# Feed-forward gate and up: two-by-two blocks in seven products

## What was changed

It takes the gate and up weights of one block of 128 columns, with rows k and k + 4 (of eight blocks of 128 rows), as a matrix of two by two blocks, and the tokens as two halves of 256. From the fourth column block on (m from 3 to 21), in both feed-forward parts, each k of four takes seven block products of 256 tokens where eight were. VectorE makes three sums of weight blocks for every panel (`mixed`), which ScalarE and GpSimd split as a panel of its own; the panel they come from is split without its first block. Four sums of token blocks (`f_sum`) are made once for each k. The products land in four PSUM banks, of which VectorE and ScalarE make gate and up (`f_gate` and `f_up`).

```diff
+    p = [("f_open", f, k) for k in range(6)] + [("f_sum", f, 0), ("f_open", f, 6), ("f_open", f, 7)]
+    p += [("fac", n), ("f_sum", f, 1), ("f_extra", f), ("bc", n)]
+    p += [("f_up", f, 0, 0, 0), ("f_sum", f, 2), ("f_up", f, 0, 1, 1), ("f_sum", f, 3)]
...
+            elif m > 2:
+                wide += [("f_pair", f, m, k) for k in range(4)]
         if gi:
-            p += [("f_down", f, gi - 1, m) for m in range(8)]
+            wide += [("f_down", f, gi - 1, m) for m in range(8)]
+    due = {}
+    for n, s in enumerate(wide):
+        p.append(s)
+        if s[0] == "f_pair" and s[3] == 3:
+            m = s[2]
+            due[n + 1] = ("f_gate", f, m)
+            due[n + 2] = ("f_up", f, (m + 2) // 4, (m - 2) % 4, m)
+        if n in due:
+            p.append(due[n])
...
+        SH = nc.alloc_sbuf_tensor_at("SH", [128, 4, 4, T // 2], F32R, offset=acc_at)
+        SL = nc.alloc_sbuf_tensor_at("SL", [128, 4, 4, T // 2], F32R, offset=ar_at + 8 * T * 4)
...
+            def quad(tiles, k):
+                assert len(blocks) % PT == 0
+                stream.append(("part", len(blocks) // PT))
+                stream.append(("mixed", len(blocks) // PT))
+                mixes[len(stream) - 1] = len(mixes)
+                for r in (128 * k, 128 * k + 512):
+                    for name, l, cols in reversed(tiles):
+                        blocks.append((name, l, [(r, 1, 128)], cols))
+                return len(stream) - 2
+            def mm_part(o, p, c, xh, xl, first, new=False):
+                w, lo = WH[:, p % RS, c:c + 128], WL[:, p % RS, c:c + 128]
+                if new:
+                    e.wait_ge(*at("panel_hi", p))
+                z = mm(o, w, xh, first, False)
+                if new and p:
+                    z.then_inc(*up("panel_used", p - 1))
+                mm(o, w, xl, False, False)
+                if new:
+                    e.wait_ge(*at("panel_lo", p))
+                return mm(o, lo, xh, False, True)
...
                 elif kind == "f_up":
                     f, gi, j, m = i
-                    if m > 1:
-                        if m > 2:
-                            lin(("gate", f, m), ("gate", f, m), WG[f], 0, cc(128 * m), range(8))
+                    if m == 2:
                         lin(("up", f, m), ("up", f, m), WU[f], 0, cc(128 * m), range(8))
+                elif kind == "f_pair":
+                    f, m, k = i
+                    if k == 0:
+                        opened[kind] = [bank(w, f, m) for w in ("gate_sum", "up_sum", "u_two", "u_three")]
+                    if m == 3:
+                        e.wait_ge(*at("sum_lo", f, k))
+                    g, u, b, c = opened[kind]
+                    le, ri = slice(0, 256), slice(256, 512)
+                    s = lambda j: (SH[:, k, j, :], SL[:, k, j, :])
+                    h = lambda k, t: (HH[:, k, t], HL[:, k, t])
+                    p = quad([(WG[f], 0, cc(128 * m)), (WU[f], 0, cc(128 * m))], k)
+                    mm_part(b[:, le], p, 128, *h(k, le), k == 0, True)
+                    mm_part(g[:, le], p, 384, *h(k + 4, le), k == 0)
+                    mm_part(u[:, le], p, 256, *s(3), k == 0)
+                    mm_part(u[:, ri], p + 1, 0, *s(0), False, True)
+                    mm_part(c[:, le], p + 1, 128, *s(2), k == 0)
+                    mm_part(b[:, ri], p + 1, 256, *s(1), False)
+                    z = mm_part(g[:, ri], p + 1, 384, *h(k + 4, ri), False)
+                    if k == 3:
+                        z.then_inc(*up("mm", "pair", f, m))
...
@@ VectorE, the three sums of weight blocks of a panel
+                    if part == "mixed":
+                        b, t = RAW[:, r % RR, :], mix_tile(p)
+                        e.wait_ge(*at(f"raw{r % RR}", r))
+                        if mixes[p] > 2:
+                            e.wait_ge(*at("panel_lo", before_mix[p]))
+                        tt(as4(t[:, 0:256]), b[:, 0:128].unsqueeze(1).to_broadcast([128, 2, 128]), as4(b[:, 128:384]),
+                           SUB).then_inc(*up("mix_one", p))
+                        e.wait_ge(*at("mix_one", p))
+                        tt(t[:, 256:384], b[:, 256:384], t[:, 0:128], SUB).then_inc(*up("mix_two", p))
+                        e.wait_ge(*at("mix_two", p))
+                        tt(t[:, 384:512], b[:, 384:512], t[:, 256:384], SUB).then_inc(*up("mixed", p))
...
@@ VectorE, the sums of token blocks
+                elif kind == "f_sum":
...
+                    ts(b, x1, w, None, MUL).then_inc(*up("sum_base", f, k))
...
+                    stt(o[:, 0], x2[:, 1], w4, b[:, 1], MUL, ADD).then_inc(*up("sum_one", f, k))
+                    tt(o[:, 2], b[:, 1], b[:, 0], SUB)
+                    tt(o[:, 1], o[:, 0], b[:, 0], SUB).then_inc(*up("sum_two", f, k))
+                    stt(o[:, 3], x2[:, 0], w4, o[:, 1], MUL, SUB).then_inc(*up("sum_four", f, k))
+                elif kind == "f_gate":
+                    e.wait_ge(*at("p_one", f, m))
+                    tt(joint[:, 3], two(psum("u_two", f, m))[:, 1], joint[:, 0], ADD).then_inc(*up("u_two", f, m))
+                    tt(joint[:, 2], two(psum("u_three", f, m))[:, 0], joint[:, 3], ADD).then_inc(*up("u_three", f, m))
+                    tt(joint[:, 1], two(psum("up_sum", f, m))[:, 1], joint[:, 3], ADD).then_inc(*up("u_four", f, m))
+                    tt(two(q), two(psum("gate_sum", f, m)), joint[:, 0:3:2], ADD).then_inc(*up("gate_sum", f, m))
+                    tt(q, q, RB, MUL).then_inc(*up("gate", f, m))
...
+                        tt(two(r), two(psum("up_sum", f, m)), joint[:, 1:3], ADD).then_inc(*up("up_sum", f, m))
+                        tt(r, r, RB, MUL).then_inc(*up("up", f, m))
...
@@ ScalarE
+                    c = 128 if part == "part" else 0
+                    act(WH[:, p % RS, c:], mix_tile(p) if part == "mixed" else RAW[:, r % RR, c:], ACT.Copy).then_inc(*up("panel_hi", p))
+                if kind == "f_sum":
+                    act(SH[:, k], summed_half(k), ACT.Copy).then_inc(*up("sum_hi", f, k))
+                elif kind == "f_gate":
+                    e.wait_ge(*at("mm", "pair", f, m))
+                    act(joint[:, 0], two(psum("u_two", f, m))[:, 0], ACT.Copy).then_inc(*up("p_one", f, m))
...
@@ GpSimd
+                    tt(WL[:, p % RS, c:], mix_tile(p) if part == "mixed" else RAW[:, r % RR, c:], f32(h), SUB).then_inc(*up("panel_lo", p))
+                elif kind == "f_sum":
+                    e.wait_ge(*at("sum_hi", f, k))
+                    tt(SL[:, k], summed_half(k), f32(SH[:, k]), SUB).then_inc(*up("sum_lo", f, k))
...
@@ the DMA queue of the weights: a buffer is free when its panel is split and its sums are made
+            def panel(r):
+                if r >= RR:
+                    p = spot[r - RR]
+                    e.wait_ge(*at("panel_lo", p))
+                    if stream[p][0] == "part":
+                        e.wait_ge(*at("mixed", p + 1))
+                e.dma_start(RAW[:, r % RR, :], wst[r]).then_inc(*land(f"raw{r % RR}", r))
```

More of the change, by code:

```diff
@@ L191, in plan_ffn @@
 def plan_ffn(f):
-    p = [("f_open", f, k) for k in range(8)]
     n = ("n1", "nff")[f]
-    p += [("fac", n), ("f_extra", f), ("bc", n)]
+    p = [("f_open", f, k) for k in range(6)] + [("f_sum", f, 0), ("f_open", f, 6), ("f_open", f, 7)]
+    p += [("fac", n), ("f_sum", f, 1), ("f_extra", f), ("bc", n)]
+    p += [("f_up", f, 0, 0, 0), ("f_sum", f, 2), ("f_up", f, 0, 1, 1), ("f_sum", f, 3)]
     tabs = [("tab", f, j) for j in range(1 if f else 3)]
+    wide = []
     for gi, g in enumerate(GROUPS):
[L197 to L200, removed]
-        if gi:
-            p += [("f_down", f, gi - 1, m) for m in range(8)]
+        for m in g:
+            if m == 2:
+                wide.append(("f_up", f, 1, 0, 2))
+            elif m > 2:
+                wide += [("f_pair", f, m, k) for k in range(4)]
+        if gi:
+            wide += [("f_down", f, gi - 1, m) for m in range(8)]
[8 more added lines that the diff above has]
+            p.append(due[n])
+        if s[0] == "f_down" and s[3] == 3 and tabs:
+            p.append(tabs.pop(0))
     return p + [("f_down", f, 5, m) for m in range(8)]
@@ L449 @@
         ("f_open", 1, 0), ("f_open", 1, 1), ("wo", 7), ("f_open", 1, 2), ("f_open", 1, 3), ("f_open", 1, 4), ("fac", "nff"), ("f_open", 1, 5),
-        ("f_open", 1, 6), ("f_open", 1, 7),
+        ("f_sum", 1, 0), ("f_open", 1, 6), ("f_open", 1, 7), ("f_sum", 1, 1),
     ],
@@ L590, in program @@
         AH, AL = sb("AH", [128, 8, T], F32R), sb("AL", [128, 8, T], F32R)
+        acc_at = -(-nc.sbuf_base // 32) * 32
         ACC = sb("ACC", [128, 8, T])
+        ar_at = -(-nc.sbuf_base // 32) * 32
         AR = sb("AR", [128, NSLOT, T])
+        SH = nc.alloc_sbuf_tensor_at("SH", [128, 4, 4, T // 2], F32R, offset=acc_at)
+        SL = nc.alloc_sbuf_tensor_at("SL", [128, 4, 4, T // 2], F32R, offset=ar_at + 8 * T * 4)
         RAW = sb("RAW", [128, RR, PT * 128])
@@ L626, in program @@
```

(147 more changed lines are left out.)

## The computation

```python
D_MODEL, SEQ, D_FF = 1024, 512, 2816

def _swiglu(h, wg, wu, wd):
    return (jax.nn.silu(h @ wg) * (h @ wu)) @ wd

x = x + 0.5 * _swiglu(_rms(x, ffn1_norm[l]), ffn1_w_gate[l], ffn1_w_up[l], ffn1_w_down[l])
...
x = x + 0.5 * _swiglu(_rms(x, ffn2_norm[l]), ffn2_w_gate[l], ffn2_w_up[l], ffn2_w_down[l])
x = _rms(x, final_norm[l])
```

## Where the time went without the edit

| | |
|---|---|
| median of 2 runs | 3111.11 us (3110.84 to 3111.39) |
| the profiled execution | 3109.54 us, span 3107.4 us |
| PE busy | 3067.1 us (99%), 15246 multiplications |
| VectorE, ScalarE, GpSimd busy | 1108.6, 1251.3, 1717.8 us |
| granted clock, mean | 0.998 |
| chain that ended last | PE 94%, DVE 4% |

### Its profile

One profiled execution on the slowest core, in us unless ns is written; L12 is line 12 of the kernel. 1 busy time (PEld: TensorE's weight loads), 2 busy tenths in 40 slices (PEclk: granted clock), 3 DMA queues, 4 the chain that ended last, 5 costly groups with the idle time before them and its releaser, 6 DMA issues.

```text
span 3107.4 us, 40589 instructions
## 1 busy us (share of the span) xinstructions
PE 3067.1 (99%) x15246; PEld 2508.0 (81%) x15246; DVE 1108.6 (36%) x2097; ACT 1251.3 (40%) x2270; POOL 1717.8 (55%) x1359
## 2 busy tenths in 40 slices
PE   9999999999999999999999999999999999999999
PEld 7888877878777788788888878878888887788887
DVE  4322321223666522223222576533112259321124
ACT  4323332233555535343223433335333457643334
POOL 5555655565555466455555623347555664665554
PEclk9999999999999999999999999999999999999999
DMA  5333322322222234233333311123333331233332
GB/s 161 104 95 96 102 71 85 92 85 75 78 69 71 74 103 123 78 93 97 96 99 99 88 55 55 49 62 92 98 95 102 99 92 52 75 96 98 95 104 90
DMA packets 149840, 275.24 MB, mean 89 GB/s; under 512 B 16528, under 2 KB 17808, under 8 KB 149520
## 3 DMA queue, kind: packets, MB, share of 16 engines
q1 hardware_dynamic: 149648, 272.66, 30.6%
HBM read 270.50 MB, written 2.10 MB: 88 GB/s over the span
## 4 chain that ended last, share of the span: by engine, by line
PE 94%; DVE 4%; issue 1%; ACT 1%; POOL 1%; DMA 0%; SPq 0%; DVEq 0%; ACTq 0%; POOLq 0%
PE PS L752 91%; PE PS L826 2%; PE PS L819 1%; DVE AR L1382 1%; DVE TMP L1388 0%; DVE TMP L1382 0%; DVE PS L1382 0%; POOL WL L2573 0%; DVE AR L1388 0%; DMA RAW<-in_wst 0%; ACT AR L2176 0%; DVE ACC L1388 0%; DVE TMP L1385 0%; POOL SM L2573 0%; DVE Z L1388 0%
## 5 line engine op out<-in xcount | busy, mean ns | idle before, releaser
L2573 POOL TENSOR_TENSOR WL<-RAW,WH 128x512 fp32r<-128x512 f32 x1002 | 1295.9, 1305 | 791.8 <-ACT WH L2176 791.0
L2176 ACT ACTIVATE WH<-RAW 128x512 fp32r<-128x512 f32 x1002 | 619.8, 628 | 998.0 <-PE PS L752 937.3
L752 PE MATMUL PS<-HH,WH 128*128 128x512 f32 x2264 | 892.1, 394 | 3.9 <-ACT AR L2176 2.6
L752 PE MATMUL PS<-HH,WL 128*128 128x512 f32 x2264 | 882.5, 390 | 1.6 <-POOL WL L2573 1.5
L752 PE MATMUL PS<-HL,WH 128*128 128x512 f32 x2264 | 881.4, 389 | 0.0
L752 PE MATMUL PS<-AH,WH 128*128 128x512 f32 (+1 forms) x1504 | 582.3, 387 | 2.3 <-DVE AL L1382 1.2
L752 PE MATMUL PS<-AL,WH 128*128 128x512 f32 (+1 forms) x1504 | 579.6, 385 | 3.2 <-DVE AL L1382 2.3
L752 PE MATMUL PS<-AH,WL 128*128 128x512 f32 (+1 forms) x1504 | 579.3, 385 | 0.0
L752 PEld LDWEIGHTS PS<-HH,WH 128*128 128x128 f32 x2264 | 425.4, 188 | 93.7 <-issue 6.0
L752 PEld LDWEIGHTS PS<-HH,WL 128*128 128x128 f32 x2264 | 424.9, 188 | 92.2 <-POOL WL L2573 2.4
L752 PEld LDWEIGHTS PS<-HL,WH 128*128 128x128 f32 x2264 | 425.5, 188 | 85.5 <-DVE HL L1388 0.2
(11 more groups left out here) (238 smaller groups left out, 2430.2 us busy)
## 6 DMA issues: line engine op xcount, KB each, us to landing
RAW<-in_wst SPq DMA_DIRECT2D x1002, 256.0 KB, 2.7
X<-in_x SPq DMA_DIRECT2D x8, 256.0 KB, 5.3
TMP<-in_p SPq DMA_DIRECT2D x8, 256.0 KB, 3.4
out<-X SPq DMA_DIRECT2D x8, 256.0 KB, 2.0
AR<-in_dm SPq DMA_DIRECT2D x1, 1024.0 KB, 6.4
AR<-in_mem SPq DMA_DIRECT2D x1, 1024.0 KB, 6.2
CST<-in_cst SPq DMA_DIRECT2D x1, 612.0 KB, 6.7
AR<-in_pos SPq DMA_DIRECT2D x2, 256.0 KB, 3.5
```

What stands on the lines that cost most here:

```text
L752: return e.matmul(o, l, r, start=a, stop=z, skip_group_check=True)
L2176: return e.activation(o, a, f, **kw)
L2573: return e.tensor_tensor(o, a, b, op)
```

## Measured

Run time went up by 4.8%.

| | before | after |
|---|---|---|
| median of 2 runs | 3111.11 us | 3259.21 us (3257.92 to 3260.5) |
| ratio, 95% interval | | 1.0476 (1.0431 to 1.0521) |
| span of the profiled execution | 3107.4 us | 3256.1 us |
| TensorE not busy within the span | 40.3 us | 157.8 us |
| granted clock, mean | 0.998 | 0.983 |

A forecast was written before the change was run, and what follows sets the result against it. TensorE was taken to bound the kernel where the change acts. From 3111 us, 31 saved in multiplications, 3 added for waiting and 4 for token sums gave 3087 us, range 3077 to 3106.

The forecast's parts named there:

- That TensorE bounds the kernel where the change acts: From 150 to 350 us TensorE was busy all 200 us at full clock; VectorE, ScalarE and GpSimd had time left.
- Multiplications of 256 tokens at 0.1196 us, so 0.81 us saved in each column block, 31 us in all: Column blocks from the fourth on, both layers: 84 multiplications take 10.05 us where 48 took 10.86; 38 blocks save about 31 us.
- VectorE's mixing of weights, about 1 us in 2.5, fits: In the changed column blocks, VectorE's sums of weight blocks take about 1 us in 2.5 and fit, with no time added.
- GpSimd's added load costs 3 us of waiting: Two splits per weight quadruple, 10.1 us of GpSimd per column block; slack from down projections and five panels ahead: 3 us in all.
- The sums of token blocks cost 2 us a layer, 4 in all: Once a layer, four GpSimd subtractions, about 10 us, where GpSimd was busy 20.4 of 32 us; 2 us allowed each time.
- The way in which it would be slower: GpSimd held up by VectorE's traffic and the three-link chain: blocks take 12 us, 43 us more, 3154 us; slower by over 2%: 0.04.

## Review

### Why the prediction was wrong

The prediction was 3087 us, faster by less than 1%; the kernel took 3259.2 us, 148 us slower than before. The main cause is contention between VectorE and GpSimd: VectorE's operations that read two tensors in SBUF do not run beside GpSimd's subtractions, and the mixing, VectorE's three operations that make the sums of each four weight blocks, stood until GpSimd's were over. With these three replaced by reductions of the same widths, order and waits, which aren't held up, the kernel took 3158.7 us: 100.5 us of the loss are this contention in the mixing.

- **That TensorE bounds the kernel where the change acts.** Right for the kernel before, which was busy in all of 200 us. The change ended that.
- **Multiplications of 256 tokens at 0.1196 us, so 0.81 us saved in each column block, 31 us in all.** The pace held wherever TensorE was fed: starts 0.12 us apart in the changed kernel. But it holds only at the upper of the clock's two levels, 2.4 GHz. After waits the granted clock fell to the lower, 1.2 GHz (0.96 on the mean from 150 to 350 us), and starts lay 0.21 us apart, which the sum had at nothing. TensorE's time out of work grew by 117.5 us (from 40.3 to 157.8); its busy time, which was to fall by 31 us, rose by 31.
- **"VectorE's mixing of weights, about 1 us in 2.5, fits."** This is the step that failed. The three operations take 0.41, 0.29 and 0.29 us alone, as reckoned. In the changed kernel they took 0.93, 0.63 and 0.63 us on the mean, 2.2 us in 2.5, on an engine that also has the evictions; those that overlapped no GpSimd instruction took 0.42 and 0.29 us. It then fed ScalarE, GpSimd and TensorE too late, one behind the other: ScalarE stood 314 us for mixed panels. The prediction added up each engine on its own. For the two engines together it would have been, per column block, an estimate from durations: 10.1 us of GpSimd, 4 x 1.0 of mixing and 3 x 0.69 of new or old products with both inputs in SBUF, 16 us where TensorE needs 10. In the trace the activations of neighbouring column blocks were rounded 13.2 to 15.4 us apart within a group, and 10.9 before the change. Four column blocks with their eight down blocks took 76.0 us and not 62.0. With GpSimd's splits cut to 128 columns of each of the two panels and VectorE untouched the kernel took 3158.5 us in its one run, which shows the same thing from the other side.
- **The rows that could have told it** were in the trace before the change. Within 3 us VectorE ran the same operation in 0.68 and in 1.77 us, and between the two GpSimd had begun to split. Later GpSimd took 2.99 us, beside a product on VectorE, for two splits that take 1.26 each alone (timelines of the kernel before):

```profile
22.09 0.68 DVE L1382 TENSOR_TENSOR AR<-AR 128x512 f32<-128x512 f32 x1
22.70 1.78 DVE L1388 SCALAR_TENSOR_TENSOR HL<-X,VC,HH 128x512 fp32r<-128x512 f32 x1
24.40 1.77 DVE L1382 TENSOR_TENSOR AR<-AR 128x512 f32<-128x512 f32 x1
...
22.15 10.19 POOL L2573 TENSOR_TENSOR WL<-RAW,WH 128x512 fp32r<-128x512 f32 x7 [3.72 <-ACT WH L2176]
...
45.04 1.57 DVE L1382 TENSOR_TENSOR TMP<-TMP 128x512 f32<-128x512 f32 x1 [1.06 <-ACT TMP L2176]
...
44.78 2.99 POOL L2573 TENSOR_TENSOR WL<-RAW,WH 128x512 fp32r<-128x512 f32 x2
```

- **GpSimd's added load costs 3 us of waiting.** Mis-sized, by how much is open. With neither mixing nor token sums the kernel took 3121.3 us, 41 us above the 3080 that the multiplications alone give. TensorE's waits for GpSimd's splits came to 16.7 us there, 15 more than before the change, and GpSimd needed 11.5 us for a column block where 10.1 were reckoned. The term leaned on five panels held ahead, but counted panels and not the time that they last: the six buffers are an estimated 7.5 us of TensorE's work now and were 16.3. A stand of ScalarE of 5 to 6 us, which is in both kernels, left TensorE idle for 4.2 us in this one and not at all in the kernel before.
- **The sums of token blocks cost 2 us a layer, 4 in all.** They cost 29 us: without them the kernel took 3230.2 us. Busy time of GpSimd was the wrong thing to look at; they stand in the orders of VectorE and ScalarE ahead of the rounded activations of the opening, for which TensorE then waited 4.7 us, and they meet the contention as well.
- **The way in which it would be slower,** GpSimd held up by VectorE's new traffic and the three-link chain, was near the mechanism of the result: the contention and the chain are there, but it was VectorE that stood. GpSimd was not at its limit (busy for 147 of the 200 us from 150 to 350); it waited for ScalarE, which waited for VectorE's mixing. It got 43 us; slower by over 2%, as it came, had a chance of 0.04. Four column blocks with their down blocks took 10.7 us more than the old 65.3, so 2.7 for each column block and not 1.1. The rest of the loss lies ahead of them, where the token sums and the first mixed blocks are: in the first part the activation of column block 6 was rounded 47 us later than before the change, and 30 us later with the token sums left out.

The price list, from differences of medians: contention in the mixing 100.5 us, mixing without it 5, token sums 32 (29 with the mixing in place), and 12 us that remain against 3108.8 of the kernel before, measured beside it, where 31 were to be gained (the before of the first comparison was 3111.1, so the list adds up to 150 and not 148). The Trainium skill, "SBUF — State Buffer", section "Who interferes with whom", states the rule behind it: a VectorE instruction with two SBUF inputs contends with a GpSimd instruction that reads SBUF, and one holds the shared port for its whole length while the other stands. The traces agree: a 128-wide subtraction of 0.29 us took up to 2.5 us beside GpSimd, and those held up ended 0.14 to 0.15 us after a GpSimd instruction had. The reductions took 0.41 and 0.29 us at all times.

### What to carry to other kernels

Saving an eighth of the multiplications pays only if the sums it needs are nearly free, and here each four weight blocks of 2.5 us of TensorE needed three more operations on VectorE and 2.6 us of splits on GpSimd in place of 1.3. When work is added to VectorE beside a GpSimd that splits without rest, add the two engines up as one for every operation that reads two tensors in SBUF, and look in the trace for the same operation in two lengths. When a step of TensorE gets shorter, reckon a ring of buffers by the time that its contents last and not by their number. A sum done "once a layer" costs what stands behind it in the engines' orders, so ask which step of TensorE waits for that.

### What the runs showed of the hardware

- A scaling of one tensor in SBUF on VectorE, read at stride 2 in float32, is held up by GpSimd like a subtraction of two (mean 0.62 us at 128 columns and 0.71 at 256, shortest 0.23 and 0.28). A reduction over an axis of length one is not (0.286 and 0.410 us on the mean). As a copy it is slower alone and much faster beside GpSimd.
- The hold is uneven because the lengths are. VectorE's subtraction of two tensors in SBUF, 0.29 us at 128 columns, stands for the rest of a GpSimd split of 1.3 us and ends 0.15 us after it; the split of a mixed panel took at most 1.74 us, 0.47 more than its shortest.
- Multiplications with 256 columns keep 0.12 us from start to start with a weight load each, and 0.21 us when the granted clock has fallen to 1.2 GHz after a wait.
